# Norm boundaries in half tiles of 512 columns, and the experts' last sum added on TensorE

**Profiler page.** The page is one execution under the profiler, slowest core; times in us unless marked ns, Lnnn a source line. Parts: engine busy times, 40 slices in busy tenths (PEclk is TensorE's granted clock), DMA queues, the critical chain, the costliest instruction groups (busy, mean ns, idle before and its releaser), DMA issues.

```text
span 2089.1 us, 31890 instructions
## 1 busy us (share of the span) xinstructions
PE 2021.8 (97%) x12043; PEld 1800.0 (86%) x12043; DVE 1565.1 (75%) x1651; ACT 1340.1 (64%) x1419; POOL 28.1 (1%) x40
## 2 busy tenths in 40 slices
PE   7999999999989999999699999999999999999996
PEld 7999999899969999999588888888888888888885
DVE  5568645645564667645599998999989899898985
ACT  5745444544455655444378787878878788787873
POOL 0000000000000000000100000000000000000000
PEclk9999999999998999999799999999999999999998
DMA  8445435455543545435389999999999999999980
GB/s 294 170 147 189 141 125 177 158 195 182 180 171 138 185 146 171 142 122 197 101 312 373 332 370 341 364 382 329 366 331 376 341 368 372 332 376 324 379 320 31
DMA packets 264484, 524.96 MB, mean 251 GB/s; under 512 B 9940, under 2 KB 12756, under 8 KB 264404
## 3 DMA queue, kind: packets, MB, share of 16 engines
q1 hardware_dynamic: 260948, 518.02, 69.8%
q10 hardware_dynamic: 3456, 5.80, 1.0%
HBM read 521.16 MB, written 1.05 MB: 250 GB/s over the span
## 4 chain that ended last, share of the span: by engine, by line
PE 77%; DVE 3%; ACT 1%; POOL 1%; issue 0%; DVEq 0%; ACTq 0%
PE ps L1355 24%; PE ps L1357 23%; PE ps L1356 23%; PE ps L1721 2%; PE ps L1763 1%; DVE x L812 0%; POOL small L1320 0%; PE ps L1738 0%; PE ps L1739 0%; DVE hT_lo L772 0%; DVE arena L764 0%; PE ps L1515 0%; PE ps L1549 0%; PE ps L1538 0%; DVE w_lo L754 0%
## 5 line engine op out<-in xcount | busy, mean ns | idle before, releaser
L754 DVE TENSOR_TENSOR w_lo<-raw,w_hi 128x1024 fp32r<-128x1024 f32 x982 | 1174.6, 1222 | 328.7 <-ACT w_hi L432 285.7
L432 ACT ACTIVATE w_hi<-raw 128x1024 fp32r<-128x1024 f32 x982 | 1024.5, 1059 | 338.7 <-PE ps L1357 329.5
L1355 PE MATMUL ps<-w_hi,br_hi 128*128 128x512 f32 x1512 | 595.8, 394 | 3.3 <-DVE br_lo L1215 2.5
L1357 PE MATMUL ps<-w_hi,br_lo 128*128 128x512 f32 x1512 | 590.7, 391 | 0.0
L1356 PE MATMUL ps<-w_lo,br_hi 128*128 128x512 f32 x1512 | 589.6, 390 | 0.0
L1355 PE MATMUL ps<-hT_hi,w_hi 128*128 128x256 f32 x1632 | 467.7, 287 | 7.3 <-DVE hT_lo L772 4.9
L1356 PE MATMUL ps<-hT_lo,w_hi 128*128 128x256 f32 x1632 | 463.3, 284 | 0.0
L1357 PE MATMUL ps<-hT_hi,w_lo 128*128 128x256 f32 x1632 | 463.3, 284 | 0.0
L1355 PEld LDWEIGHTS ps<-w_hi,br_hi 128*128 128x128 f32 x1512 | 284.6, 188 | 61.2 <-issue 2.6
L1357 PEld LDWEIGHTS ps<-w_hi,br_lo 128*128 128x128 f32 x1512 | 284.5, 188 | 60.8
L1356 PEld LDWEIGHTS ps<-w_lo,br_hi 128*128 128x128 f32 x1512 | 284.9, 188 | 57.4
(11 more groups left out here) (225 smaller groups left out, 1395.9 us busy)
## 6 DMA issues: line engine op xcount, KB each, us to landing
raw<-in_moe_w_gate_dram SPq DMA_DIRECT2D x112, 1024.0 KB, 6.6
raw<-in_moe_w_up_dram SPq DMA_DIRECT2D x112, 1024.0 KB, 6.8
raw<-in_moe_w_down_dram SPq DMA_DIRECT2D x112, 1024.0 KB, 6.7
raw<-in_w_in_dram SPq DMA_DIRECT2D x92, 1024.0 KB, 4.8
raw<-in_w_branch_dram SPq DMA_DIRECT2D x12, 1024.0 KB, 5.0
raw<-in_dense_w_gate_dram SPq DMA_DIRECT2D x11, 1024.0 KB, 5.0
raw<-in_dense_w_up_dram SPq DMA_DIRECT2D x11, 1024.0 KB, 5.0
raw<-in_dense_w_down_dram SPq DMA_DIRECT2D x11, 1024.0 KB, 5.0
```

Source lines behind the costliest of these rows:

```text
L432: act.activation(w_hi[:, k % NSPL, cols], raw[:, k % RING, cols], ACT.Copy).then_inc(hi_ready, 1)
L754: dve.tensor_tensor(w_lo[:, k % NSPL, cols], raw[:, k % RING, cols], w_hi[:, k % NSPL, cols].bitcast(F32), ALU.subtract).then_inc(lo_ready, 1)
L1355: pe.matmul(o, l_hi, r_hi_, start=start, stop=False, skip_group_check=True)
L1357: return pe.matmul(o, l_lo, r_hi_, start=False, stop=True, skip_group_check=True)
```

**Starting point.**

- median of 3 runs: 2087.79 us (2087.72 to 2092.95)
- the profiled execution's own time: 2090.93 us
- its span: 2089.1 us
- mean granted clock of TensorE in it: 0.982
- TensorE matmul busy: 2021.8 us (97%)
- VectorE busy: 1565.1 us (75%)
- ScalarE busy: 1340.1 us (64%)
- GpSimd busy: 28.1 us (1%)
- TensorE idle before turning `xn` (L1415), ended by `xn` (L764): 23.9 us, 8 times
- TensorE idle before L1355, ended by `hT_lo` (L772): 12.1 us, 6 times

**Reference program.**

```python
def rms_norm(x, g):
    return x * lax.rsqrt(jnp.mean(x * x, axis=-1, keepdims=True) + EPS) * g

for i in range(2):
    h = rms_norm(x, g_mix_pre[i])
    proj = h @ w_in[i]
    ...                                    # three branches, gates -> merged
    x = x + rms_norm(merged @ w_out[i], g_mix_post[i])
    h = rms_norm(x, g_ffn_pre[i])
    y = swiglu(h, ...) if i == 0 else moe_swiglu(h, ...)      # top 2 of 8 experts
    x = x + rms_norm(y, g_ffn_post[i])
    gate = sigmoid(rms_norm(x, ple_g_in[i]) @ ple_w_gate[i])
    e = (p[i] @ ple_w_proj[i]) * gate
    x = x + rms_norm(e, ple_g_post[i])
```

**Patch.** All steps of a boundary work on halves of 512 columns; square sums come in two columns per tile, already scaled by 1/1024, and one instruction adds them and the epsilon. The order of VectorE's steps differs by boundary. After the experts' loop TensorE adds `yacc` into PSUM with an identity matmul, and the norm reads PSUM.

```diff
+            def x_square(n, t, j):
+                ...
+                act.activation(junk[2 * t + j], half(x_flat, t, j), ACT.Square, scale=DM ** -0.5,
+                               accum_out=small[:, 2 * t + j:2 * t + j + 1]).then_inc(ssq, 1)
+            def y_square(n, ys, t, j):
+                act.wait_ge(ssq, 4 * (n + 1))
+                act.activation(junk[2 * t + j], ys(t, j), ACT.Square, scale=DM ** -0.5,
+                               accum_out=small[:, 4 + 2 * t + j:5 + 2 * t + j]).then_inc(post_ssq, 1)
 ...
                 for u in range(U_MIX):
+                    if u == U_MIX - 1:
+                        post_mixer_early(i)      # ScalarE and VectorE
                     split(0, base + u + LEAD)
 ...
 # VectorE, norm before a sublayer
-                for t in range(NT):
-                    dve.wait_ge(ssq, NT * n + t + 1)
-                    dve.tensor_scalar(small[:, 2 + t:3 + t], small[:, t:t + 1], 1.0 / DM, EPS, ALU.mult, ALU.add)
-                    dve.wait_ge(rstd_ready, NT * n + t + 1)
-                    dve.tensor_scalar(xn[:, DM * t:DM * t + DM], x[:, t, :], small[:, 8 + t:9 + t], None, ALU.mult)
+                if n == 0:
+                    x_variance(n, 0)
+                dve.wait_ge(rstd_ready, NT * n + 1)
+                normalise(n, 0, 0, DM)
+                x_variance(n, 1)
+                dve.wait_ge(rstd_ready, NT * n + 2)
+                normalise(n, 1, 0, 512)
+                normalise(n, 1, 512, DM)
 ...
 # VectorE, norm of the result
-            def post_norm(n, ys):
-                post_start(n)
-                for t in range(NT):
-                    variance(n, t)
-                    gain(n, ys, t)
-                    update(n, t)
+            def post_mixer_early(i):
+                n = 3 * i
+                post_start(n)
+                gain(n, y_mixer, 0, 0, 1)
+                gain(n, y_mixer, 1, 0, 2)
+            def post_mixer(i):
+                n = 3 * i
+                y_variance(n, 0, 3)
+                gain(n, y_mixer, 0, 1, 3)
+                update(n, 0, 0, 1)
+                y_variance(n, 1, 4)
+                gain(n, y_mixer, 1, 1, 4)
+                update(n, 0, 1, 3)
+                update(n, 1, 0, 2)
+                x_variance(n + 1, 0)
+                update(n, 1, 1, 4)
+            def post_by_tile(n, ys):        # dense, experts
+                post_start(n)
+                gain(n, ys, 0, 0, 1)
+                y_variance(n, 0, 2)
+                gain(n, ys, 0, 1, 2)
+                update(n, 0, 0, 1)
+                update(n, 0, 1, 2)
+                gain(n, ys, 1, 0, 3)
+                y_variance(n, 1, 4)
+                gain(n, ys, 1, 1, 4)
+                update(n, 1, 0, 3)
+                x_variance(n + 1, 0)
+                update(n, 1, 1, 4)
 ...
 # VectorE, per-layer embedding
-                post_norm_sb(3 * i + 2, y_ple, product)
+                post_start(n)
+                product(0, 0, 1)
+                product(1, 0, 2)
+                ple_gain(0, 0, 1)
+                ple_gain(1, 0, 2)
+                if i < DEPTH - 1:
+                    split(turns, k + U_PLE)
+                product(0, 1, 3)
+                ple_gain(0, 1, 3)
+                y_variance(n, 0, 3)
+                update(n, 0, 0, 1)
+                product(1, 1, 4)
+                ple_gain(1, 1, 4)
+                y_variance(n, 1, 4)
+                update(n, 0, 1, 3)
+                update(n, 1, 0, 2)
+                if i < DEPTH - 1:
+                    x_variance(n + 1, 0)
+                update(n, 1, 1, 4)
 ...
-            def last_sum(t):
-                accumulate(sweeps * NE, t, 2 + 2 * t)
-                dve.wait_ge(e_acc, sweeps * (NE * 2) + (2 + t))
-            post_norm_sb(4, y_experts, last_sum)
+            post_by_tile(4, y_experts)
 ...
 # TensorE, after the experts' loop
-                pe.wait_ge(e_xlo, sweeps * NE + 1)
-                scatter(sweeps * NE, 0)
-                scatter(sweeps * NE, 1, 4)
+            def last_scatter(sweeps):
+                pe.wait_ge(e_xlo, sweeps * NE + 1)
+                pe.wait_ge(e_acc, sweeps * (NE * 2) + 1)
+                for t in range(NT):
+                    for j in range(2):
+                        pe.matmul(y_experts(t, j), ident, half(yacc, t, j), start=True, stop=False, ...)
+                pe.wait_ge(e_ylo, sweeps * NE + 3)
+                for t in range(NT):
+                    for j in range(2):
+                        cols = slice(512 * j, 512 * j + 512)
+                        pe.matmul(y_experts(t, j), selct[:, P * t:P * t + P], ye_hi[:, cols], start=False, ...)
+                        pe.matmul(y_experts(t, j), selct[:, P * t:P * t + P], ye_lo[:, cols], start=False, ...)\
+                          .then_inc(e_scat, 1)
 ...
 # TensorE, projection of the second per-layer embedding, ahead of its tile 0
-                lambda: pe.wait_ge(e_acc, sweeps * (NE * 2) + 3))
+                lambda: pe.wait_ge(post_gain, 4 * 5))
 ...
 # TensorE, last unit of a sublayer: y0_done after each of the first three halves of a two-part unit
-                    if t == 0:
-                        ins.then_inc(y0_done, 1)
+                        if (t, j) != (1, 1):
+                            ins.then_inc(y0_done, 1)
```

More of the change, by code:

```diff
@@ L137, in build @@
         utmp = area(15)
+        x_flat = x.rearrange("p t d -> p (t d)")
         xn = arena[:, 0:2048]
         gained = arena[:, 1024 * 14:1024 * 16]
-        junk = area(17)
+        junk = [arena[:, 1024 * a + 512 * j:1024 * a + 512 * j + 512] for a in (17, 19) for j in range(2)]
         gb = area(18)
@@ L241, in h_turned, with half, y_mixer, y_dense @@
             return ps[:, b + S * k:b + S * k + S]
[L243 to L260, removed]
+        def half(ap, t, j):
+            return ap[:, DM * t + 512 * j:DM * t + 512 * j + 512]
+        def y_mixer(t, j):
+            return half(ps[:, 2048:4096], t, j)
+        def y_dense(t, j):
+            return half(ps[:, 0:2048], t, j)
+        def y_experts(t, j):
+            return half(ps[:, 1024:3072], t, j)
+        def y_ple(t, j):
+            return half(eprod, t, j)
         def unit_w(w, k):
@@ L432, in split @@
                     act.activation(w_hi[:, k % NSPL, cols], raw[:, k % RING, cols], ACT.Copy).then_inc(hi_ready, 1)
+            def x_square(n, t, j):
+                if n:
+                    act.wait_ge(x_ready, 4 * (n - 1) + 2 * t + j + 1)
+                else:
+                    act.wait_ge(x_loaded[t], 32)
+                act.wait_ge(post_ssq, 4 * n)
+                act.activation(junk[2 * t + j], half(x_flat, t, j), ACT.Square, scale=DM ** -0.5,
+                               accum_out=small[:, 2 * t + j:2 * t + j + 1]).then_inc(ssq, 1)
             def pre_norm(i, m):
-                n = 3 * i + m
                 for t in range(NT):
[L437 to L445, removed]
+                    for j in range(2):
+                        x_square(3 * i + m, t, j)
                 if m:
@@ L462, in pre_norm_hi, with post_dense, post_experts @@
                        .then_inc(hT_hi_ready, 1)
-            def post_norm(n, ys, ready=None):
-                for t in range(NT):
[L467 to L472, removed]
+            def y_square(n, ys, t, j):
[3 more added lines that the diff above has]
+            def post_mixer_early(i):
+                unit_done(act, 0, U_L0 * i + U_MIX - 2)
+                for t in range(NT):
+                    y_square(3 * i, y_mixer, t, 0)
+            def post_mixer(i):
+                act.wait_ge(y0_done, Y_BEFORE[3 * i] + 1)
+                y_square(3 * i, y_mixer, 0, 1)
+                unit_done(act, 0, U_L0 * i + U_MIX - 1)
+                y_square(3 * i, y_mixer, 1, 1)
+            def post_dense(k):
+                for t in range(NT):
+                    for j in range(2):
+                        if (t, j) == (1, 1):
+                            unit_done(act, 0, k)
+                        else:
+                            act.wait_ge(y0_done, Y_BEFORE[1] + 2 * t + j + 1)
+                        y_square(1, y_dense, t, j)
+            def post_experts(sweeps):
+                for t in range(NT):
+                    for j in range(2):
+                        act.wait_ge(e_scat, sweeps * (NE * 2) + (2 * t + j + 1))
+                        y_square(4, y_experts, t, j)
             def h_vec(i, d, step):
@@ L704, in ple, with sigmoid, square @@
             def ple(i, turns, k):
-                for u in range(2, U_PLE) if i == DEPTH - 1 else range(2, U_PLE + LEAD):
-                    split(turns, k + u)
-                for t in range(NT):
-                    y_done(act, 3 * i + 2, t, turns, k + U_PLE - 1)
-                    act.activation(sig[:, DM * t:DM * t + DM], y_dense(t), ACT.Sigmoid).then_inc(pl_sig, 1)
-                post_norm(3 * i + 2, y_ple, lambda t: act.wait_ge(pl_prod, 2 * i + t + 1))
+                n = 3 * i + 2
```

(94 more changed lines are left out.)

45 lines of the change are left out of this document (22 added, 23 removed).

**Forecast.** TensorE, 97% busy, was taken to bound the kernel, idle only at six boundaries. Mixers 2, dense 0.4, experts 3, embeddings 3.1 and 2.4 us sum to 10.9 us, rounded down for fixed costs: 2077.5 us, range 2073 to 2083.

**Outcome.** Change in run time: -0.27%.

The changed kernel took 2082.62 us in the median of 10 runs (2081.10 to 2087.69), the kernel before 2088.91 us (10 runs, 2087.41 to 2092.95). The ratio is 0.9973 with a 95% interval of 0.9964 to 0.9982: 6.3 us by the medians, 3.8 to 7.5 us by the interval. The forecast was 10.3 us, to 2077.5 us; the measured time lies near the slow end of its range (2073 to 2083 us), and a change within 0.3%, as measured here, had been given a chance of 0.12.

What follows compares the result with a forecast made beforehand.

Steps and rivals of the forecast that it cites:

- TensorE bounds the kernel and stands only at the six boundaries; nothing else moves: Whole kernel: TensorE 97% busy, idle only at six norm boundaries; time off the serial chain there comes off the total.
- After a mixer the chain through the last square falls from 6.7 to 5.7 us, 1.0 us at each: After both mixers: final square halved, TensorE turns half-normalised tiles, three half updates remain; 2 us off in all.
- Dense layer 0.4 us: After the dense layer: fewer steps behind the last half, but projection and turns nearly fill TensorE; about 0.4 us off.
- Experts 3 us: After the experts: two whole-tile sums of 1.22 us go, identity matmuls mostly fit TensorE's idle time; net 3 us off.
- the excess of the matmuls: After the experts: four identity matmuls put at 3.4 us against 2.60 us of TensorE idle, 0.9 us too long.
- the last half has fewer steps behind it: After the dense layer and the experts: fewer steps follow the last half; no separate size given.
- its case for slower: After experts: low-clock identity matmuls, projection waiting for four gains; in mixers, early squares delaying weight splits; 2095 us, slower 0.02.
- Embedding 2.4 us at the tail and 3.1 behind layer 0: At both embeddings: the longest chain per tile, halved; 2.4 us off at the end, 3.1 us after layer 0.
- the chain in halves: At the embedding: sigmoid, product, square, root and two updates fall from 6.6 us to about 4.2 us.
- the halved norm of tile 1: After layer 0's embedding: the halved norm following the embedding's chain, included in the 3.1 us off there.

**Why the time fell by 6.3 us and not by 10.3.**

The change took 6.3 us off (2088.91 to 2082.62 us), and the main cause is the embedding's two boundaries. A **stop** is here the time from the start of a sublayer's last matmul to the start of the next sublayer's first (at the end, to the end of the span). With the embedding's steps alone put back to whole tiles (and ScalarE's table for the sigmoid loaded early, as in the kernels before and after) the kernel took 2088.24 us, 5.6 us more, and its two stops grew from 11.46 and 10.21 to 13.45 and 12.00 us. The experts' sum on TensorE comes second. With that alone changed in the kernel before, it took 2086.10 us, ratio 0.9984 (0.9976 to 0.9993), and the stop behind the experts fell from 19.40 to 17.23 us; in the changed kernel another order of VectorE's steps and a projection partly at the half clock left 0.09 us of this in the profiled execution, and two runs with the same code there, at the full clock, had 1.7 us. The mixers and the dense layer gave 0.75 us together in the traces. The two parts' times, 5.6 and 3.0 us by the medians, add to 2.3 us more than the whole, about what the spread of such runs (5 to 7 us within one kernel) leaves open.

Point by point, with what the prediction said:

- *TensorE bounds the kernel and stands only at the six boundaries; nothing else moves.* Right that the gain is in the boundaries: the work between the stops differed by 0.87 us of 2010 in the traces. That small sum hides two larger ones, 2.06 us more in the dense layer and 1.99 us less in the second mixer, each at a stage's head where the granted clock differed (below). Not right that TensorE stands only there: it also waited 2.5, 2.4 and 2.0 us inside the experts' stage, in both kernels alike.
- *After a mixer the chain through the last square falls from 6.7 to 5.7 us, 1.0 us at each.* Wrong by mechanism: the stops fell by 0.19 and 0.07 us. Two steps failed. The chain itself did not get shorter: from the last square to the end of the last normalisation it took 6.72 us (390.08 to 396.80) where it had taken 6.71. Halves brought 0.62 us up to the root of tile 0, and lost it again: 0.44 us in that root, which now ran beside an update (0.99 against 0.55 us), the rest in the variance of two columns (0.21 against 0.15) and in tile 1's normalisation in two pieces (0.88 against 0.75). And TensorE did not wait for tile 1. Behind mixer 0 it turned all of tile 0 first, at the half clock (1.2 of 2.4 GHz), 0.23 us a block, and when it came to tile 1 that had been ready for some 0.4 us in the kernel before, and its first half for some 0.7 us in the changed one; only the arrival of tile 0 counted, whose normalisation the change left whole, and that improved by 0.19 us. With nothing changed but the order of the turns, half of tile 0, half of tile 1, then the rest, this stop fell by another 0.43 us. Behind mixer 1 tile 1 does count, but a GpSimd memset, issued after the last root, stretched its normalisation to 2.39 us (2.27 before); it ended 8.65 us after the last matmul (8.66 before), and VectorE's further work for the router followed from there. GpSimd and VectorE in the changed kernel:

```profile
1010.74 1.81 POOL L1423 MEMSET arena<- 128x2048 f32 x1
```
```profile
1010.82 2.39 DVE L808 TENSOR_SCALAR arena<-x,small 128x512 f32<-128x512 f32 x2 [0.66 <-POOL small L1413]
```

- *Dense layer 0.4 us, as the projection and the turns fill TensorE.* Right in size, 0.49 us, and in that TensorE had no gap until 595.7 us. But the stop lasted to 598.68 us, and what ended it was VectorE: the end of tile 1's normalisation, which came 6.65 us after the last matmul of the dense layer instead of 7.14, and two weight splits (2.36 us together) between it and `hT_lo`. VectorE in the changed kernel:

```profile
593.90 0.89 DVE L808 TENSOR_SCALAR arena<-x,small 128x512 f32<-128x512 f32 x2 [0.67 <-POOL small L1413]
594.70 2.36 DVE L796 TENSOR_TENSOR w_lo<-raw,w_hi 128x1024 fp32r<-128x1024 f32 x2
```

- *Experts 3 us.* Right that the identity matmuls fit (3.59 us of records; the scatter started 0.27 us later, where 0.9 was feared) and that two sums of 1.22 us go. Wrong in the net: 0.09 us in the trace, 0.08 us in another run with the same code there, and 1.7 us in two more (one with the embedding in whole tiles, one with the mixers' early halves left out), whose projection ran at the full clock. The prediction's own terms, two sums (2.44 us) less the excess of the matmuls (3.4 less 2.60 is 0.8 us, it says 0.9), give about 1.5 us; for the other 1.5 of its 3 it says only that the last half has fewer steps behind it, and with the gains ahead of the updates in both, halves were worth 0.64 us (17.23 us in whole tiles, 16.59 in halves). And it had the projection's wait only in its case for slower, and not in its sum: tile 0's updates went ahead of tile 1's gains, TensorE waited 2.44 us for the fourth gain, and part of the projection then ran at the half clock. With the four gains moved ahead of the updates the stop was 16.59 us.
- *Embedding 2.4 us at the tail and 3.1 behind layer 0.* Right mechanism at the tail, too large: 1.64 us. The mis-sized term is the chain in halves: from the last sigmoid to the last update it took 5.28 us instead of the 4.2 forecast (6.59 before). An update of 512 columns took 0.75 us against 1.28 whole, a variance of two columns 0.21 against 0.15, a root beside an update 0.99 against 0.55, and the last product waited for an update issued ahead of it. Behind layer 0 it was 1.59 us. There, as behind mixer 0, TensorE turned both tiles back to back at the half clock, so the halved norm of tile 1, which the forecast added, did not count; tile 0's arrival did, and the turns started 7.08 us after the last matmul instead of 8.66.

In sum: 4.07 us of stops in the traces, 5.65 us if the stop behind the experts is taken as 17.73 us, where its projection ran at the full clock; the second is an estimate, as the unprofiled executions have no trace. Both lie within the measured 3.8 to 7.5 us. What failed was to follow one chain, that of tile 1, at every boundary, to take its halves as free of new costs, and to leave out what stood ahead of it, or of tile 0, in the queues of VectorE and TensorE.

**What to carry to other kernels.**

Halving the steps of a chain that crosses four engines halves only what has nothing queued ahead of it: write out each engine's order, and check which wait each new piece stands behind. Where a second engine's work (here a projection) waits on the chain's middle, release that first and do the updates later. After halving, look again at who ends last; behind two of the six boundaries it was TensorE's own turns, whose order had not been changed with the rest.

**What the runs showed of the hardware.**

The clock that TensorE is granted after a stop varies between runs of the same code, and what that costs is more than some boundaries gave. Behind mixer 0, in the window from 398 to 402 us, the kernel before had 0.90 and the changed kernel 0.50. A 512-column matmul starts every 0.43 us at the half level of 1.2 GHz and every 0.23 us at 2.4 GHz. The dense stage between its stops took 186.50 us in the kernel before and 188.56 in the changed one, but 186.51 in the changed kernel with the experts' gains moved ahead of the updates, whose dense code is the same; from 400 to 404 us the granted clock was 1.00, 0.50 and 1.00. In the second mixer it is the other way round: 373.15 us between its stops in the kernel before and 371.16 in the changed one, with a granted clock of 0.54 and 1.00 from 634 to 638 us. The experts took 1010.4 to 1015.2 us, and the difference sits in their first 45 us: from one of ScalarE's writes of `br_hi` on (1062.63 us in the changed kernel, the same instruction in the others), 970.3 to 970.5 us were left in all eight traces. TensorE's windows in the changed kernel, whose experts start at 1018.13 us (us, busy, granted clock, DMA share, GB/s):

```profile
1026.00:1036.00 10.00, 7.72 (x36) 0.51 0.16 45
1036.00:1046.00 10.00, 7.52 (x28) 0.66 0.16 61
```

The same windows with the turns of `xn` by half tiles; the experts start at 1015.88 us there, so the same work comes about 2 us earlier:

```profile
1026.00:1036.00 10.00, 6.26 (x39) 0.75 0.30 106
1036.00:1046.00 10.00, 10.00 (x45) 1.00 0.34 113
```

GpSimd and VectorE hold each other up. The root of one column took 0.55 us while VectorE read PSUM or stood, and 0.99 us when it started during an update that reads two SBUF tiles. In the kernel before, beside the memset of 1.81 us, which started 0.09 us ahead of it (1012.50 against 1012.59), a normalisation that elsewhere took 0.75 us lasted 2.27 us. The Trainium skill, "SBUF — State Buffer", in its section "SBUF: two separate sides", says that the two engines share one port pair as an exclusive lock for a whole instruction: VectorE takes it in a 2-port mode or, against a GpSimd instruction that reads SBUF, with two SBUF inputs, and whichever engine starts second waits. The trace agrees for the root, and for the order of memset and normalisation; that the normalisation runs in such a mode the trace does not show.

ScalarE's table load took 1.28 us, and once it came behind a wait it went onto the path: with the embedding in whole tiles, its two stops were 1.05 and 1.02 us longer than with the table loaded early. The Trainium skill, "ScalarE: Activation LUTs", in its section "What ACT_TABLE_LOAD costs", states 1283 ns for the load itself, which agrees. Why the load moved behind the wait in that run is open.
